# Decay rows by transposes, a longer warm-up and three shifts in the order of a hybrid decoder step

### Which function is being tuned?

```python
G = jnp.cumsum(gc, axis=-1)                       # decays, chunks of 64
diff = G[..., :, None] - G[..., None, :]
decay_mat = jnp.where(tril, jnp.exp(jnp.where(tril, diff, 0.0)), 0.0)
kk = jnp.einsum('nbhid,nbhjd->nbhij', kc, kc)
A = jnp.where(strict, bc[..., :, None] * kk * decay_mat, 0.0)
M = A + jnp.eye(C, dtype=jnp.float32)
sol = lax.linalg.triangular_solve(M, rhs, left_side=True, lower=True, unit_diagonal=True)
...
o = o * lax.rsqrt(jnp.mean(o * o, -1, keepdims=True) + RMS_EPS) * p['dn_norm_g']
o = o * jax.nn.silu(og)
br_b = o.reshape(B, L, DN_V) @ p['w_dn_out']
mixed = jax.nn.sigmoid(g_a) * br_a + jax.nn.sigmoid(g_b) * br_b
```

### Which lines change?

Seven edits. The warm-up products before the first gates become seven instead of three. `wbd`, the weights of the raw gates, is loaded ahead of the first part of x. `kt` comes two slices later, and `kf` starts one slice later. The rows of summed decays are made by transposing the broadcast column of sums (`gcol`), no longer by a product of the broadcast decays with a triangle of ones; they wait for the copied sums. The stages `xt` and `d1` go by turns, tile by tile. VectorE's steps of the delta norm form a stage of their own, `onz`, after the convolution's norm. The low part of one more memory chunk is VectorE's and no longer GpSimd's.

```diff
-WARM_UP = 3
+WARM_UP = 7
...
-LOW_ON_VECTOR = [0, 1, 4] + list(range(len(WINDOWS) + 6, DENSE + SLOTS - FF_SLOT0))
+LOW_ON_VECTOR = [0, 1, 4] + list(range(len(WINDOWS) + 5, DENSE + SLOTS - FF_SLOT0))
...
-PLAN = [("bd", 0, 2), 7, ("bdT", 0, 1), 4, ("bdS", 0, 1), 5, 6, ("kt", 0, 4), 2, ("kt", 4, 5), 3, ("kf", 0, 3), 3, ("kf", 3, 5),
+PLAN = [("bd", 0, 2), 7, ("bdT", 0, 1), 4, ("bdS", 0, 1), 5, 8, ("kt", 0, 4), 2, ("kt", 4, 5), 2, ("kf", 0, 3), 2, ("kf", 3, 5),
...
-        ("xt", 0, 4), ("d1", 0, 4), 1, ("y1", 0, 4), ("vt", 0, 4), ("x1", 0, 4), ("d2", 0, 4), ("vt", 4, 5), 1,
+        ("xt", 0, 1), ("d1", 0, 1), ("xt", 1, 2), ("d1", 1, 2), ("xt", 2, 3), ("d1", 2, 3), ("xt", 3, 4), ("d1", 3, 4), 1, ("y1", 0, 4), ("vt", 0, 4), ("x1", 0, 4), ("d2", 0, 4), ("vt", 4, 5), 1,
...
-PLAN += [("cvr", 0, 1), ("on", 0, 1), 1, ("cvn", 0, 1), 1, ("cvs", 0, 1), 1, ("cvz", 0, 1)]
+PLAN += [("cvr", 0, 1), ("on", 0, 1), 1, ("cvn", 0, 1), 1, ("cvs", 0, 1), 1, ("cvz", 0, 1), 1, ("onz", 0, 1)]
...
         half_of_first(0)
+        load(wbd[:], A["wbd"], "wbd_loaded")
         load(x[:, 0:2], A["xT"][:, 0:2], "x_loaded0")
-        load(wbd[:], A["wbd"], "wbd_loaded")
...
             out = free("grow", t)
-            pe.wait_ge(*gate_step("ld_ready"))
-            each_head(out, lambda o, h: product(o, ld[:, t, h:h + 1].broadcast_to([P, P]), triu)).then_inc(S("grow"), 1)
+            pe.wait_ge(S("gg_taken"), 1)
+            each_head(out, lambda o, h: T.transpose(o, gcol[:, t, h:h + 1].broadcast_to([P, P]), ident)).then_inc(S("grow"), 1)
...
-        def on(i):
+        def delta_normed(i):
...
-                "on": on, "cvn": cvn, "cvs": cvs, "wot": wot, "turn": turn, "lnst": lnst, "hidt": hidt, "ff2": ff2, "yst": yst,
+                "onz": delta_normed, "cvn": cvn, "cvs": cvs, "wot": wot, "turn": turn, "lnst": lnst, "hidt": hidt, "ff2": ff2, "yst": yst,
```

More of the change, by code:

```diff
@@ L162 @@
          ("ff2", 4, 5), ("hidt", 4, 6), ("ff2", 5, 8), ("yst", 0, 2)]
-NO_BANK = ("kts", "bdS", "cvr", "cvs", "cvz", "ff2", "hidt", "resid", "yst")
+NO_BANK = ("kts", "bdS", "cvr", "cvs", "cvz", "onz", "ff2", "hidt", "resid", "yst")
 PRODUCTS = [(x[0], i) for x in PLAN if not isinstance(x, int) and x[0] not in NO_BANK for i in range(x[1], x[2])]
```

### What did one profiled run look like?

The page is one execution under the profiler, slowest core; times in us unless marked ns, Lnnn a source line. Parts: engine busy times, 40 slices in busy tenths (PEclk is TensorE's granted clock), DMA queues, the critical chain, the costliest instruction groups (busy, mean ns, idle before and its releaser), DMA issues.

```text
span 411.3 us, 7410 instructions; the slowest of 8 cores (406.6 to 411.3 us)
## 1 busy us (share of the span) xinstructions
PE 393.9 (96%) x2928; PEld 313.7 (76%) x2928; DVE 228.6 (56%) x402; ACT 208.2 (51%) x375; POOL 118.9 (29%) x126
## 2 busy tenths in 40 slices
PE   5999999999989999999989999999999999999993
PEld 1599999999848889659989373998794577676761
DVE  1466978766671461433283312155117899898954
ACT  3339798755973537011553212214107777677731
POOL 3022420049999994962420010051000000000000
PEclk9699999999998999999999999999999999999999
DMA  6972220876770021562099999995577999999950
GB/s 154 322 260 106 103 104 2 278 234 209 224 272 14 2 104 14 182 215 104 14 300 314 337 336 330 341 374 215 161 251 274 321 311 335 332 336 344 367 86 29
DMA packets 18082, 88.52 MB, mean 215 GB/s; under 512 B 4416, under 2 KB 6720, under 8 KB 8064
## 3 DMA queue, kind: packets, MB, share of 16 engines
q1 hardware_dynamic: 18048, 88.05, 64.8%
HBM read 86.80 MB, written 1.24 MB: 214 GB/s over the span
## 4 chain that ended last, share of the span: by engine, by line
PE 89%; DVE 4%; ACT 2%; DMA 2%; issue 1%; SPq 0%; DVEq 0%; ACTq 0%
PE bank L780 39%; PE bank L913 18%; PE bank L735 14%; PE bank L743 9%; PE bank L749 5%; DMA wbd<-wbd 2%; PE bank L808 1%; DVE inverse_t L1859 1%; DVE delta_out L1914 1%; PE bank L938 1%; PE bank L944 1%; PE bank L950 1%; PE bank L1002 1%; ACT w_hi L1336 0%; PE bank L1212 0%
## 5 line engine op out<-in xcount | busy, mean ns | idle before, releaser
L1618 DVE TENSOR_TENSOR ring_lo<-ring,ff_hi 128x2048 fp32r<-128x2048 f32 x28 | 63.6, 2289 | 8.1 <-ACT ff_hi L1336 8.0
L1336 ACT ACTIVATE ff_hi<-ring 128x2048 fp32r<-128x2048 f32 x28 | 53.3, 1914 | 9.5 <-PE bank L780 9.5
L1336 ACT ACTIVATE w_hi<-ring 128x1024 fp32r<-128x1024 f32 x24 | 24.9, 1053 | 49.4 <-PE bank L780 23.7
L619 POOL TENSOR_TENSOR ring_lo<-ring,w_hi 128x1024 fp32r<-128x1024 f32 x11 | 26.1, 2381 | 64.3 <-ACT w_hi L1336 64.2
L780 PE MATMUL bank<-x_hi,w_hi 128*128 128x260 f32 x128 | 37.7, 294 | 0.0
L780 PE MATMUL bank<-x_hi,ring_lo 128*128 128x260 f32 x128 | 36.6, 286 | 0.0
L780 PE MATMUL bank<-x_lo,w_hi 128*128 128x260 f32 x128 | 36.5, 285 | 0.0
L612 POOL TENSOR_TENSOR conv_out<-conv_out,conv_tap 128x408 f32<-128x408 f32 x30 | 31.9, 1064 | 2.4
L735 PE MATMUL bank<-x_own,ring 128*128 128x96 f32 (+1 forms) x256 | 30.0, 274 | 0.0
L1618 DVE TENSOR_TENSOR ring_lo<-ring,w_hi 128x1024 fp32r<-128x1024 f32 x13 | 15.6, 1223 | 25.7 <-ACT w_hi L1336 25.6
L735 PEld LDWEIGHTS bank<-x_own,ring 128*128 128x128 f32 x256 | 29.5, 192 | 0.0
(11 more groups left out here) (339 smaller groups left out, 905.1 us busy)
## 6 DMA issues: line engine op xcount, KB each, us to landing
ring<-w SPq DMA_DIRECT2D x75, 1024.0 KB, 8.8
x<-xT SPq DMA_DIRECT2D x4, 544.0 KB, 10.3
ring<-w SPq DMA_DIRECT2D x2, 512.0 KB, 9.3
mem<-memT SPq DMA_DIRECT2D x1, 1024.0 KB, 10.3
cache_k<-kT SPq DMA_DIRECT2D x1, 1024.0 KB, 22.5
cache_v<-v SPq DMA_DIRECT2D x1, 1024.0 KB, 24.7
consts<-cst SPq DMA_DIRECT2D x1, 540.0 KB, 8.4
g<-g SPq DMA_DIRECT2D x1, 288.0 KB
```

Source lines behind the costliest of these rows:

```text
L619: G.tensor_tensor(low, w, high.bitcast(f32), sub).then_inc(low_made(n)[0], 1)
L1336: A_(high, w, ACT.Copy).then_inc(S("w_hi"), 1)
L1618: TT(low, w, high.bitcast(f32), sub).then_inc(low_made(n)[0], 1)
```

### How long did it take before?

| | |
|---|---|
| median of 3 runs | 412.86 us |
| profiled execution, its time | 413.15 us |
| span of its slowest core | 411.3 us (cores: 406.6 to 411.3) |
| TensorE busy | 393.9 us, 96% |
| VectorE / ScalarE / GpSimd busy | 228.6 / 208.2 / 118.9 us |
| chain of waits, TensorE's share | 89% |
| mean DMA rate | 215 GB/s |

### What was predicted before the run?

TensorE, busy for 96% of the span, was taken to bound the kernel. 2.2 + 2.2 + 1.4 + 1.5 = 7.3 us, less 0.9 given back, made 412.9 - 6.4 = 406.5 us, range 404.0 to 409.5.

### What happened to the run time?

The kernel now needs 0.96% less time.

The changed kernel takes 408.2 us (median of 6 runs, 407.99 to 409.08) against 412.86 us: the ratio of the two, from all runs compared, is 0.9904, with a 95% interval of 0.9881 to 0.9926 (the quotient of the medians is 0.9887). The profiled execution took 408.23 us with a span of 406.4 us on its slowest core, core 5; before it was core 7 with 411.3 us.

What follows compares the result with a forecast made beforehand.

Steps and rivals of the forecast that it cites:

- The keys: Turning of the keys, two slices later with one slice less before they are turned back: 0.9 us given back.
- The start: Warm-up and first gates: eight more warm-up records end near 10.5 us if the clock rises, about 2.2 us less.
- The decay rows: Rows of summed decays on TensorE: forty records of about 0.11 us become twenty, so about 2.2 us goes.
- The inverse: Three one-tile waits, 2.0 us in all: products of a tile just turned fill the second and third, 1.4 us less.
- The delta norm: ScalarE's split of a memory weight no longer waits for VectorE's 5 us of norm: the longest wait, 1.5 us, goes.

### Why was the forecast right, and where it was wrong?

The forecast was 406.5 us with a range of 404.0 to 409.5; the kernel takes 408.2 us. Direction and range held. The main cause of the gain is that TensorE, which sets the span, lost records, waits and time at the lower clock in four places: between the slowest cores of the two traces 2.55 us at the start, 2.33 at the decay rows, 4.04 at the inverse and 1.43 up to the products of the convolution branch. The main cause why the kernel gains 4.7 us by the medians (4.0 by the ratio) and not more is that turning the keys later put a wait of 2.9 us, and on most cores the low clock behind it, on TensorE's path. TensorE's stretch from its last gate record to its first query product, which holds the turning of the keys, was 49.7 us long before and is 52.6 to 55.1 us long in the changed kernel. With the keys alone put back to their old place it was 49.7 us on seven of eight cores, and the kernel took 405.43 us (0.9851 of the time before, where the changed kernel has 0.9904; the intervals of the two ratios overlap, so it is the stretch that shows it). Point by point:

- **The keys: the step that failed.** The forecast gave back 0.9 us for one slice less between the two turns of the keys. The cost is 3.0 us on the best core and 5.4 us on the slowest. The place was right, the reason not: what counts is not the distance to the second turn but the bank of the fifth tile. The five tiles of the first turn go through four PSUM banks, so the fifth waits until VectorE has scaled the first. Two slices later, VectorE and ScalarE first serve a value head, and the fifth tile waits 2.90 us for that scaling. With VectorE alone scaling the first four tiles ahead of that head's taps (the multiply-adds of the short convolution), the wait fell to 1.5 us, and 1.2 us of new waits came up at the fifth tile on the core looked at. Some 0.9 us of VectorE's delay is a copy ahead of the taps that took 1.11 us instead of 0.17 beside a GpSimd instruction; no run takes that away. The forecast counted slices on TensorE and did not follow the order in which the other engines meet the same plan.
- **The clock behind a wait: left out of the sum.** After 2.90 us without work a 128x260 record took 0.42 us instead of 0.28, and the granted clock of the ten us around it was 0.66 on the slowest core. With twelve spare products in the wait the clock stayed at 1.00 on all eight cores from 52 to 66 us, and the kernel took 407.3 us. The Trainium skill says of this, in "TensorE: Matmul & The Clock Gate", Part 1: "the default state is throttled, and activity releases the throttle"; the trace agrees, with a granted clock of 1.00 from 8 to 18 us on all eight cores behind seven warm-up products, and of 0.66 to 0.83 behind three and a wait (of 3.32 us on the core looked at).
- **The start: right in kind.** 2.2 us were forecast, the warm-up to end near 10.5 us. It ended at 10.42 us, and the start is 2.55 us shorter between the slowest cores and 1.50 us on the mean of the eight. With three warm-up products and all else as changed the gates end 1.18 us later on the mean, and the clock is low there on all eight cores; so most of the gain is the clock, as forecast. The 0.32 us left for the earlier load of the gates' weights is less than the mean differs between executions of the same start (17.72 to 18.41 us), so no gain by that load is shown.
- **The decay rows: right.** 2.2 us were forecast, and 2.33 us are gone on every core, 47.75 to 45.42 us from the first query product to the last filler slice ahead of the inverse, a stretch that no other edit touches. Twenty transposes take 2.5 us of busy time against 4.8 us for forty product records, and no wait came with the new input. The Trainium skill's "TensorE: Matmul & The Clock Gate" has among its Terms a transpose mode, "4× faster for FP32". The records here show a factor of two between a product (two records of 276 ns) and a transpose (one of 272 ns), and the measurement decides.
- **The inverse: too low on the slowest core.** 1.4 us were forecast from the waits of the slowest core, by turning and multiplying tile by tile. The stretch around it is 0.9 to 1.5 us shorter on six cores, but 4.0 us between the slowest ones. Cores 3 and 7, which set the span before, took 10.4 and 10.5 us there where the others took 8.0: they had three waits of 2.0 us in all and not two of 1.1, and a granted clock of 0.84. The forecast counted 1.4 us of the 2.0 and nothing for the clock. With the old order put back the kernel took 410.95 us; by the ratios to the kernel before, 0.9966 against 0.9904, the alternation is worth 0.0062 x 412.9 = 2.6 us. Its trace shows the waits (7.98 us, and 8.87 us on the two cores with three, against 6.47 to 7.09) and no low clock. So some 1.6 us of the 10.5 are the clock, by an estimate from 10.5 and 8.87 us, and a low clock at this place is seen in the trace of the kernel before alone.
- **The delta norm: right in size, wrong in cause as far as the runs go.** 1.5 us were forecast for the order of VectorE's steps, and 1.4 us are gone on every core (98.05 to 96.64). With the old order and all else as changed only 0.42 us of it came back. The other 1.0 us came with the edit that the forecast gave no price, the low part of one memory chunk on VectorE instead of GpSimd: before, a product of the delta norm took 2.59 us beside GpSimd's part and 0.46 us without it. What the order would have given with that part still on GpSimd was not run.

The time lies within the range partly by luck, because two misses offset each other: on the slowest cores of the two traces the keys cost 4.5 us more than forecast, and the inverse gave 2.6 us more.

### What carries over to other kernels?

When several engines follow one plan, moving a stage by some slices moves it past other stages on every engine: follow the reader of the oldest buffer through the queues of its own engine before counting the slack in slices. Price a wait of TensorE as the wait and the slow records behind it (here 2.9 us and up to 2.5 us more), and look at the clock of every core, since the slowest one sets the time. Before work is moved between VectorE and GpSimd, look which VectorE instructions run at the same time: the overlap can cost more than the work itself (here 2.13 us on a product, against 1.22 us for the low part on VectorE).

### What did the hardware show beyond that?

A VectorE instruction with two operands in SBUF that meets a GpSimd subtraction ends only after it: 2.59 us instead of 0.46 in the kernel before, on all eight cores (2.58 to 2.59), and 2.78 us instead of 0.75 for the taps on one core with the keys put back. The Trainium skill has this in "SBUF — State Buffer", Terms: the port pair which the two share is exclusive for the whole instruction, and "the loser **fully blocks**". The traces agree, as the VectorE instructions ended 0.31 us and 0.55 us after the GpSimd one. Small copies within SBUF meet it too: one of three columns took 1.11 us instead of 0.17 in the changed kernel, and one took 2.23 to 2.24 us on seven cores with the keys put back, ending with the GpSimd instruction. Where GpSimd's instruction falls decides what that costs: on those seven cores only the copy was late, on the eighth the taps, and there TensorE waited 2.16 us.

The clock did not fall on every core after the same wait. With 2.9 to 3.0 us of waiting at the same piece of work, the granted clock of 56 to 66 us was 1.00 on cores 2, 3 and 7, 0.83 on cores 0, 1, 4 and 6, and 0.66 on core 5, and the stretch of the keys was 52.6 to 52.9, 53.8 to 55.0 and 55.1 us (the 55.0 of core 0 holds 0.9 us of another wait, for the load of the delta state). What decides it between the cores these runs do not show.
